# Where projection jobs, transposes and attention items stand in TensorE's order

**Profiler page.** The page is one execution under the profiler, slowest core; times in us unless marked ns, Lnnn a source line. Parts: engine busy times, 40 slices in busy tenths (PEclk is TensorE's granted clock), DMA queues, the critical chain, the costliest instruction groups (busy, mean ns, idle before and its releaser), DMA issues.

```text
span 2360.6 us, 39064 instructions; the slowest of 8 cores (2349.9 to 2360.6 us)
## 1 busy us (share of the span) xinstructions
PE 1852.7 (78%) x10495; PEld 855.5 (36%) x10676; DVE 1363.2 (58%) x2885; ACT 1435.4 (61%) x2296; POOL 212.5 (9%) x224
## 2 busy tenths in 40 slices
PE   5998576788777587777877888898888788866795
PEld 2554243444334233333332343333334333323342
DVE  2332575455565345685657646766645666574686
ACT  1222242255566476676766788998688898833462
POOL 1000000000000000021111000211000111100131
PEclk9999787789897798898988899999898999987897
DMA  9898572011112554345534411322330221241332
GB/s 164 190 232 210 104 123 48 19 40 42 40 35 49 170 101 108 92 94 126 137 76 125 143 39 56 108 72 81 125 99 1 90 90 56 79 154 61 111 142 80
DMA packets 60816, 230.82 MB, mean 98 GB/s; under 512 B 7152, under 2 KB 25152, under 8 KB 43584
## 3 DMA queue, kind: packets, MB, share of 16 engines
q0 software_dynamic: 18704, 87.41, 19.8%
q1 hardware_dynamic: 37552, 138.79, 17.0%
q10 hardware_dynamic: 4352, 2.10, 0.3%
HBM read 223.79 MB, written 59.64 MB: 120 GB/s over the span
## 4 chain that ended last, share of the span: by engine, by line
PE 46%; DVE 15%; ACT 14%; issue 14%; DMA 9%; DVEq 1%; ACTq 1%; POOL 1%; SPq 0%; POOLq 0%
PE PS L895 9%; PE PS L506 7%; PE PS L993 6%; ACT ARENA L1178 4%; PE PS L854 4%; PE PS L887 4%; PE PS L838 3%; PE PS L858 3%; ACT ARENA L1174 2%; PE PS L873 2%; DMA ARENA<-xmt 2%; ACT ARENA L1343 1%; PE PS L841 1%; DVE ARENA L1816 1%; DVE ARENA L1710 1%
## 5 line engine op out<-in xcount | busy, mean ns | idle before, releaser
L895 PE MATMUL PS<-ARENA 128*128 128x512 bf16 (+1 forms) x2037 | 427.0, 362 | 69.6 <-DVE ARENA L1780 45.6
L1174 ACT ACTIVATE ARENA<-PS 128x1024 f32<-128x1024 f32 (+4 forms) x333 | 299.8, 900 | 153.2 <-PE PS L841 85.9
L1272 ACT ACTIVATE ARENA<-PS 128x1024 bf16<-128x1024 f32 (+3 forms) x320 | 287.5, 898 | 67.5 <-PE PS L858 58.5
L1178 ACT ACTIVATE ARENA<-ARENA 128x1024 bf16<-128x1024 f32 (+4 forms) x333 | 310.3, 932 | 1.3
L506 PE MATMUL PS<-ARENA 128*128 128x512 bf16 (+1 forms) x1055 | 268.0, 408 | 38.3 <-DVE ARENA L1368 12.5
L895 PEld LDWEIGHTS PS<-ARENA 128*128 128x128 bf16 x2080 | 188.3, 102 | 287.5 <-issue 116.1
L1680 DVE TENSOR_TENSOR ARENA<-ARENA 128x1024 bf16<-128x1024 bf16 (+3 forms) x288 | 175.3, 609 | 123.1 <-ACT ARENA L1178 86.0
L1333 ACT ACTIVATE ARENA<-PS,CONVP 128x512 f32<-128x512 f32 (+1 forms) x220 | 151.6, 699 | 112.5 <-PE PS L895 93.3
L993 PE MATMUL PS<-ARENA 128*128 128x512 bf16 (+1 forms) x732 | 185.7, 400 | 28.8 <-DVE ARENA L1816 27.8
L838 PE MATMUL PS<-ARENA,KT 64*128 64x512 bf16 (+3 forms) x640 | 161.8, 372 | 54.7 <-ACT ARENA L1272 53.5
L854 PE MATMUL PS<-ARENA,C 128*128 128x512 bf16 (+3 forms) x603 | 174.9, 369 | 18.7 <-ACT ARENA L1178 13.0
(11 more groups left out here) (192 smaller groups left out, 2246.6 us busy)
## 6 DMA issues: line engine op xcount, KB each, us to landing
ARENA<-w_up SPq DMA_DIRECT2D x30, 1024.0 KB, 5.8
ARENA<-lnp POOLq DMA_DIRECT2D x24, 512.0 KB, 7.3
ARENA<-w_dn SPq DMA_DIRECT2D x12, 1024.0 KB, 6.0
ARENA<-w_up POOLq DMA_DIRECT2D x10, 1024.0 KB, 10.3
w_up<-ARENA SPq DMA_DIRECT2D x10, 1024.0 KB, 6.4
xur<-ARENA SPq DMA_DIRECT2D x8, 1024.0 KB, 16.3
ARENA<-xur SPq DMA_DIRECT2D x8, 1024.0 KB, 6.1
ARENA<-xo POOLq DMA_DIRECT2D x16, 512.0 KB, 7.4
```

The lines of the kernel that those rows point to most:

```text
L895: ins = pe.matmul(PS[:, b, 0:n], wslot(*wkey)[:, kc, fc * 128:(fc + 1) * 128], XT[:, kc, c0:c0 + n], start=kc == 0, stop=kc == 7)
L1174: act.activation(out=EXPZ_of(z, rows), in_=z, func=AF.Exp, scale=0.125).then_inc(*mark("expz", *key))
L1178: act.activation(out=sp, in_=EXPZ_of(z, rows), func=AF.Ln, bias=1.0, scale=1.0).then_inc(*mark("sp", *key))
L1272: act.activation(out=ATT[it["x"]][:, :, it["q0"]:512], in_=z_of(it), func=AF.Exp, scale=0.125).then_inc(*read_mark("z", *it["job"]))
```

**Old kernel.**

- median of 3 runs: 2366.29 us (2365.23 to 2389.13)
- profiled execution's own time: 2362.1 us
- its span on the slowest core (core 4): 2360.6 us (cores: 2349.9 to 2360.6)
- TensorE matmul busy: 1852.7 us, 78%
- ScalarE busy: 1435.4 us, 61%
- VectorE busy: 1363.2 us, 58%
- granted TensorE clock, core 4: 0.887 of full speed
- chain that ended last, by engine: PE 46%, DVE 15%, ACT 14%, issue 14%, DMA 9%

**Task.**

```python
def trunk_layer(x, mem_k, mem_v, ret_s0, sb_k_past, sb_v_past, conv_past, past_len, ...):
    rq, rk, rv, rg, sq, sk, sv = jnp.split(x @ w_in, IN_SPLITS, axis=-1)
    rq = rope(split_heads(rq, RET_HEADS), pos)
    rk = rope(split_heads(rk, RET_HEADS), pos) * (RET_DK ** -0.5)
    ro, ret_state = retention(rq, rk, rv, ret_s0, min(CHUNK, t))
    ro = ro * lax.rsqrt(jnp.mean(jnp.square(ro), -1, keepdims=True) + RMS_EPS)
    ro = merge_heads(ro.astype(x.dtype)) * jax.nn.silu(rg)
    ...
    so = merge_heads(stick_breaking_attention(sq, k_all, v_all, pos))
    mix = jnp.concatenate([ro, so], axis=-1) @ w_o
    x = layer_norm(DN_ALPHA * x + mix, ln1_g, ln1_b)
    x = layer_norm(DN_ALPHA * x + memory_attention(x, mem_k, mem_v, w_q_mem, w_o_mem), ln2_g, ln2_b)
    f, conv_state = conv_ffn(x, conv_past, w_up, conv_w, conv_b, w_down)
    x = layer_norm(DN_ALPHA * x + f, ln3_g, ln3_b)
    return x, sk, sv, ret_state.astype(ret_s0.dtype), conv_state
```

**Change tried.** Three things in the plan change; no engine's code for a unit does.

- The 8 projection jobs of a round of retention stand before steps 1, 3, 4, 6, 8, 9, 11 and 12, where they stood before steps 0 to 7.
- In a dense part the transpose of a token tile after the first layer norm (`t1`) comes one tile later. Three places get a cost of 20 (`CHAIN`) for the dealing of items: after the last tile's first layer norm (an empty unit, taken out of the list afterwards), the last tile's second norm (`ln2b`, which had 0), and the last gate (`gate` 21, which had 0).
- 7 items, not 4, stand alone between retention and the dense parts, so 253 are dealt there and not 256.

```diff
-    OPEN, FILLED = 11, 6
+    OPEN, FILLED, CHAIN = 11, 6, 20
...
                 yield OPEN, ("wo", k, 0)
             if 1 <= k <= n:
                 yield 0, ("ln1b", k - 1)
+            if k == n:
+                yield CHAIN, ("none",)
             if k < n:
                 yield OPEN, ("wo", k, 1)
                 yield 0, ("ln1", k)
-            if 1 <= k <= n:
-                yield 3, ("t1", k - 1)
+            if k >= 2:
+                yield 3, ("t1", k - 2)
...
             if k >= 4:
-                yield 0, ("ln2b", order[k - 4])
+                yield CHAIN if k == n + 3 else 0, ("ln2b", order[k - 4])
...
             if k == 2:
-                yield 0, ("gate", 21)
+                yield CHAIN, ("gate", 21)
...
+    BESIDE = (1, 3, 4, 6, 8, 9, 11, 12)
+
     def retention_work():
 
         for u in range(9):
             if u == 1:
                 yield 6, ("m2",)
             for j in range(13):
-                if u < 8 and j < 8:
-                    yield 4, ("p2", u, j)
+                if u < 8 and j in BESIDE:
+                    yield 4, ("p2", u, BESIDE.index(j))
                 if u > 0:
                     yield (4, 2, 4, 2, 4, 3, 4, 5, 3, 3, 2, 3, 2)[j], ("r2", u - 1, j)
...
-    for n, it in enumerate(range(k0, k0 + 4)):
+    for it in range(k0, k0 + 7):
         PLAN += [("u", it), ("v", it)]
-    k0 += 4
+    k0 += 7
     for s in range(3):
         k1 = k0 + (len(ITEMS) - k0) // (3 - s)
         assert k0 > SLOT_END[s] + 1 and (s < 2 or k1 == len(ITEMS))
-        PLAN += list(spread([(c, ("d", s) + u) for c, u in dense_units(s)], item_tokens(k0, k1)))
+        PLAN += [t for t in spread([(c, ("d", s) + u) for c, u in dense_units(s)], item_tokens(k0, k1)) if t[2:] != ("none",)]
         k0 = k1
-    PLAN += [("d", 3) + u for _, u in dense_units(3)]
+    PLAN += [("d", 3) + u for _, u in dense_units(3) if u != ("none",)]
```

**Forecast.** The prediction took TensorE, with holes, to bound the kernel: 2366 us less 20 in retention and less 15 in the dense parts (27 filled, 12 given back) gave 2331 us, between 2298 and 2362.

**Effect.** Slower: a run takes 0.72% more time than it did.

The kernel with the change takes 2385.17 us (median of 4 runs, 2381.52 to 2422.81) against 2367.63 us for the kernel before: a ratio of 1.0072, 95% interval 1.0049 to 1.0095, so 17 us slower. The ratio leaves out the slow runs, in which the cores of one die show a lower granted clock, as in the one of 2422.81 us. The prediction was 2331 us, between 2298 and 2362.

A forecast was written before the change was run, and what follows sets the result against it.

The forecast's parts named there:

- The retention step: Retention, steps 8 to 12 of a round: moved projections and items fill 35% of 60.6 us of TensorE waits, about 20 us.
- the first of the two waits: Retention: the second tile's scores wait for the normed output's PSUM bank, 35.0 us in 8 waits; part of the 60.6 us.
- the other side: Retention and dense parts: norm chains lengthen 32 us, nothing fills, 12 us lost, near 2390 us; slower by over 1% given 0.07.
- The dense waits aimed at: Dense parts with items: TensorE's waits on layer norm (23.6 us) and last gate (20.8 us); 60% of 44.4 filled, 27 us.
- The items come out of other places; I give back 12 us: Dense parts: waits for a bank (45.6 us) and last exponential (41.9 us) get some 7% fewer or more crowded items, costing 12 us.

**Why the prediction was wrong.**

The kernel was forecast 35 us faster and came out 17 us slower (ratio 1.0072, 1.0049 to 1.0095).

**The main cause is where the dealt attention items land inside the channels of dense part 0.** The change of costs and of the number of items shifted the rhythm of the dealing, so that in channels 1 to 10 the item stands behind the channel's four up-projections and not between them. A channel with one item takes 11.9 us with the item behind and 8.7 with it inside (means over 18 and 32 channels of three kernels). With those ten items moved back inside, and nothing else, the changed kernel took 0.9949 of the time before, where the change as made took 1.0072: 29 us, more than the whole loss. The reverse edit, in a kernel with the dense edits alone (0.9916), brought it to 1.0051, 32 us more. The stretch from the first to the twelfth gate product moved by as much: 154.3 to 126.5 us, and 122.7 to 154.9 us.

It is the largest cause and not the only one. The kernel before had the items of channels 8 to 11 behind as well, so against it this stretch lost 17.2 us (137.1 to 154.3). Laid side by side as means over the eight cores, the changed kernel is 6.8 us behind at the last normed output of retention, 15.3 at the first output projection, 33.4 at the twelfth gate product of dense part 0, 22.4 at its last, and 20.7 at the end. Of the 11.0 us given back between the twelfth and the last gate product, part is again the place of the items (channels 16 to 19 now have them inside, where they stood behind) and part is that two items fewer stand there; the next stretch, with two more, lost 5.1 again.

*Why the place matters.* The ring has three PSUM banks, and a channel of dense part 0 has four up-projections. The fourth needs the first one's bank, which comes free only after ScalarE has done the item's last activations, the gate and its eviction, and VectorE its taps. With the item inside, TensorE has its 8 matmuls to do ahead of that claim; with the item behind, it stood idle for 3.85 us in the channel looked at, and ScalarE then for 4.20 us. Of the 27.8 us between the two forms of the stretch, shorter bank waits make 18.5 and the same matmuls at a better clock (0.96 of full speed granted and not 0.85) 10.9; other idle time is 1.6 longer. The comparison with dense parts 1 and 2 fits this, where a channel has two up-projections on the same ring: there it takes 6.1 us with the item inside and 6.4 with it behind (62 and 33 channels of the same three kernels).

**The retention step: 20 us of gain forecast, 8 us of loss measured.** I took 35% of the 60.6 us that TensorE waits for the normed output as filled. With the spread projections alone the kernel took 1.0035 of before, and those waits were 68.5 us. With 28 us between forecast and outcome, this is the term of the sum that was furthest off. The prediction had said why for the first of the two waits: the second tile's scores claim the bank of the first output after one projection and one update, in the old order and in the new, and this wait grew from 35.0 to 43.7 us. The trace showed the same for the other: the transpose's wait for its data fell from 25.6 to 7.1 us, but a moved projection now claims that bank and waits 17.7 us itself. I had written down the ring and then still counted a gain from work that must pass through it. The mechanism that I gave for the other side, ScalarE's copy ahead of the norm lengthening both norm chains of a round by 2 us each, holds in half its size and not in its cause. From the last output matmul to the normed output the second tile of a round takes 7.6 us where it took 5.5, the first 10.2 as before. But with the value projections' copies put off behind the next retention step it stayed at 7.7, the waits fell only to 63.9 us, and the kernel took 1.0103. (The terms of that way, 32 and 12 us on 2366, also add up to 2410 and not to the 2390 that I wrote.) What makes up the 8 us stays open; 6.7 of them arise by the end of the first round.

**The dense waits aimed at: filled, as forecast, but little of it reached the time.** Those on the layer norm and on the last gate fell by 39.0 us, from 44.4 to 5.4, where a fall of 27 was forecast. The waits for a bank and for the last exponential rose by 12.6 and 17.0 us, where I had given back 12 for both. The dense edits alone took 0.9916 of before, 20 us faster against the 15 forecast, but mostly for another reason: that plan happens to have the items of nearly every channel of dense part 0 inside, and its stretch takes 122.7 us where it took 137.1 (with 19 items and not 20). That stretch and the one up to the last gate product are together 27 us shorter, more than the kernel gained. How much the filled waits bring by themselves wasn't separated.

**"The items come out of other places; I give back 12 us": this is the step that failed behind the main cause.** From the first output projection to the end the changed kernel lost 5.4 us, where a gain of 15 was forecast. I treated a moved item as a change in density, some 7% fewer. Yet the stretch that got worse, by 17.2 us, has 20 items before and after. The dealing is a count against a running sum, and three small edits ahead of a stretch of equal channels decide on which side of a unit every item of it falls. No sum over waits could show this; listing the two plans beside each other would have. The trace of before had the price in it: 8.5 to 9.3 us a channel with the item inside (channels 2 to 6), 11.0 to 12.3 with it behind (8 to 11).

**The lone items: left out of the sum.** Three more items between retention and the dense parts cost about 9 us where they stand, and alone this edit took 1.0036 of before. The sum had no term for them.

The three parts, each tried alone, multiply to 0.9916 x 1.0035 x 1.0036 = 0.9987. The whole took 1.0072. The 20 us between are no property of a part: each part alone leaves at least half of the channels 1 to 10 with the item inside, and only the dense edits and the three more lone items together put all ten behind (where the projections stand doesn't change the dealing there).

**What to carry to other kernels.**

Where filler is dealt by cost into a repeated body, its place within the body can matter more than its number: fix it rather than let a running sum find it, and compare the emitted orders after any change of a cost upstream. Count the claims on a ring in one body. With four claims on three banks the filler was worth 3.2 us a channel more ahead of the fourth claim than behind it (8.7 for 11.9 us); with two claims it was worth 0.3 us (6.1 for 6.4). Before work is moved to fill a wait, ask whether it goes through the very resource that is waited for: here a projection that needs a bank of the same ring took over the wait for the bank instead of covering it (17.7 us).

**What the runs showed of the hardware.**

A wait of TensorE was paid twice. After idle times of 3.85 and of 2.85 us, the next 8 matmuls of 512 columns took 3.57 us at a granted clock of 0.50; after 1.52 us they took 1.89 us at 1.00. These are the two levels, 1.2 and 2.4 GHz. With the items behind, the stretch of the changed kernel has ten such waits, of 2.2 to 4.6 us, and the eight matmuls after each took 2.8 to 3.6 us. With ten items moved inside it has fourteen: twelve of 0.8 to 1.5 us, each followed by 1.89 us for the eight, and two of 2.85 us, each followed by 3.57 us. Over the stretch the difference between the two came to 10.9 us of PE busy time for the same matmuls.

The Trainium skill's page "TensorE: Matmul & The Clock Gate" describes this in the section "A second HAM failure mode: psum-queue depth-cycling": a kernel that cycles through PSUM banks idles briefly between groups of matmuls, so that the clock gate goes back and forth between its two levels, and throughput is lost between the groups. The case here agrees, with 0.85 against 0.96 granted over the stretch.
